# First merge gate's product in four pieces among the last steps of attention; the wait for the attention result at the third merge product

## The chip, the cores and the metric

The kernel runs on one core of a Trainium2 chip. The metric is the device time of one execution in microseconds (us). The kernel of before takes 1987.34 us, the median of three runs (1986.85 to 1989.1).

## The reference, cut to what matters

The program is one step of a trunk of two layers over 512 latent and 128 context tokens, 640 columns in all, with a model width of 1024. In each layer one input projection feeds three mixers side by side: A, a short gated convolution; B, gated linear attention; C, windowed attention with eight heads. Each mixer's result is projected back to the model width, multiplied by a sigmoid gate that is a product of the layer's input, and the three are added:

```
def trunk_layer(x, cond, lw, ctx):
    h = rms_norm(x, norm1_g) * (1 + sc1) + sh1
    (a_b, a_c, a_h, g_q, g_k, g_v, g_r, g_lf, g_lb,
     t_q, t_k, t_v, m_a, m_b, m_c) = split_cols(h @ w_in)
    ...
    z = (jax.nn.sigmoid(m_a) * (y_a @ w_branch[0])
         + jax.nn.sigmoid(m_b) * (y_b @ w_branch[1])
         + jax.nn.sigmoid(m_c) * (y_c @ w_branch[2]))
    x = x + gt1 * (z @ w_out)
```

After that come a second norm and a mixture of experts, which the change does not touch. The product behind the gate of B, `m_b`, needs only `h`; it needs nothing of the attention result `y_c`.

## The kernel before, in words

All five engines run programs written out by hand, in a fixed order, and meet at semaphores. A wait stands in front of one instruction, and everything behind it on that engine waits too.

Every product with a weight is done in three passes: the weight and the activations are each split in a high and a low part (`w_hi`, `w_lo`, `hT_hi`, `hT_lo`), and high by high, high by low and low by high are summed in PSUM. `feature` (line 1831) computes 128 output features by 640 tokens: for each of `nk` chunks of 128 input features, three passes of two matmuls with 320 columns each. With `nk=8` that is 48 matmuls, with `nk=4` 24. Weights ("units") are loaded by SP into six slots, split by POOL (lines 805 and 807) into a ring of three, and used by PE in the order of the list `ORDER`. PE's `feature` waits for the split (`s_split`) and reports the unit as used (`s_used`), which frees the ring place for the unit three later.

Attention works head pair by head pair (`PAIRS` = 4) and in each over five token blocks: scores on PE (line 2086), softmax on DVE and ACT, `turn` (line 2099, transposes of the probabilities into PSUM), a copy to SBUF on ACT (`probs_copy`, line 1096), `weigh` (line 2116, the product with the values), and after the fifth block `take_y` on DVE (lines 1532 to 1536), which takes the result from PSUM banks 4 and 5 and reports `s_yc`. The loop over `STEPS` skews these: in step (p, b) PE does the `weigh` of the block before, the `turn` of block b of pair p-1, and the scores of block b of pair p. A table, `DENSE`, puts a dense unit (Q, mA or yA: queries, the gate of A, the branch of A) into most steps. The last row of steps, (4, 0) to (4, 4), has no scores left, and `DENSE` holds one unit there, yA 7 in step (4, 1).

Then comes the merge loop, n = 0 to 7, one for each 128 output features: mB (the gate of B, 48 matmuls), four small matmuls for the next modulation (`ada_quad`, line 1869), yB (the branch of B, 24), mC (48), `ada_quad` again, yC (24). `merge_pair` puts the four products of one n in turn into three pairs of PSUM banks: for n = 0 mB stands in banks 0 and 1, yB in 2 and 3, mC in 4 and 5. Ahead of the loop PE waits for `s_yb` (B's result) and `s_yc` (attention's result):

```
weigh(PAIRS - 1, PT)
pe.wait_ge(s_yb, SET + (l + 1) * HEADS)
pe.wait_ge(s_yc, SET + (l + 1) * 4)
for n in range(KC):
```

ACT takes each gate's sigmoid out of PSUM (line 1135), DVE multiplies it with the branch (lines 1568 and 1574) and adds. Branch A's part was stored in DRAM by ACT (line 1079) and is loaded again for each n (line 1125).

Of the kernel before, what the change touches and what calls it, by code (L numbers as in the profile page):

```python
# [21 lines left out]
P = 128  # L22

DEPTH, D = 2, 1024
KC = D // P
SAMPLE, PROMPT = 512, 128
TOK = SAMPLE + PROMPT
TILES = TOK // P
# [17 lines left out]
SET = 1  # L46
# [17 lines left out]
PAIRS = AH // KVH  # L64
# [7 lines left out]
STEPS = [(p, b) for p in range(PAIRS + 1) for b in range(TILES)]  # L72
ORDER += [("Q", 0), ("mA", 0), ("yA", 0)] + [DENSE[s] for s in STEPS if s in DENSE]
ORDER += [(w, n) for n in range(KC) for w in ("mB", "yB", "mC", "yC")]
ORDER += [("out", j) for j in (0, 1, 2, 3, 4, 5, 7, 6)]
# [129 lines left out]
def build(nc, a, out_yp, out_ys, out_st, out_ck, out_cv):  # L205
    with ExitStack() as ctx:
# [4 lines left out]
        def sem(name):  # L211
            sems.append(ctx.enter_context(nc.semaphore(name)))
            return sems[-1]
# [200 lines left out]
        def two(i, m=P):  # L414

            return ps[0:m, 2 * i:2 * i + 2, 0:HT]
# [8 lines left out]
        def in_two(ap):  # L425
            return ap.rearrange("p (a n) -> p a n", a=2)
# [20 lines left out]
        s_split, s_used = sem("unit_split"), sem("unit_used")  # L447
# [10 lines left out]
        s_ya, s_yb, s_yc = sem("conv_y_ready"), sem("gla_y_ready"), sem("attn_y_ready")  # L458
        s_kraw, s_rot, s_rope, s_kt, s_kc, s_qc = (sem(n) for n in (
            "attn_raw_copied", "attn_rotated", "attn_roped", "attn_keys_turned", "attn_keys_copied", "attn_prompt_copied"))  # L460
        s_sc, s_sce, s_nm, s_ex, s_p, s_pt, s_pte, s_ao = (sem(n) for n in (
            "attn_scores", "attn_scores_taken", "attn_max", "attn_exp", "attn_probs", "attn_probs_turned", "attn_pT_copied", "attn_out"))
# [73 lines left out]
        def merge_pair(n, i):  # L536

            return (4 * n + i) % 3
# [316 lines left out]
        def _(act):  # L855
# [32 lines left out]
            for l in range(DEPTH):  # L888
# [46 lines left out]
                def used(what, i):  # L935

                    return SET + l * UNITS + UNIT[what, i] + 1
# [162 lines left out]
                stored = 0  # L1100
                for p, b in STEPS:
                    if p:
# [3 lines left out]
                    what, n = DENSE.get((p, b), ("", 0))  # L1106
# [14 lines left out]
                for n in range(KC):  # L1121
                    act.wait_ge(s_zAs, SET + 16 * (l + 1) * KC)
                    if n:
                        act.wait_ge(s_zAu, SET + l * KC + n)
                    act.dma_start(zA[:, :], zA_d[n * P:(n + 1) * P, :]).then_inc(s_zAl, 16)
                    for i, what in enumerate(("mB", "mC")):
                        act.wait_ge(s_used, used(what, n))
                        if n:
                            act.wait_ge(s_zm, SET + (l * KC + n - 1) * 2 + i + 1)
                        else:  # L1130
                            act.wait_ge(s_yc, SET + (l + 1) * 4)
                        if n:

                            act.wait_ge(s_z, SET + l * KC + n)
                        A(in_two(sg[:, i, :]), two(merge_pair(n, 2 * i)), ACT.Sigmoid).then_inc(s_sig, 1)  # L1135
                        if n == KC // 2 and i == 0:
                            store_mod(l, 1)
# [133 lines left out]
        def _(dve):  # L1271
# [24 lines left out]
            for l in range(DEPTH):  # L1296
# [251 lines left out]
                branch_a(0)  # L1548
                for s, (p, b) in enumerate(STEPS):
                    if p < PAIRS:  # L1550
                        scores(p, b)
                    if s and STEPS[s - 1][0] < PAIRS:
                        normalise(*STEPS[s - 1])
                    if b == 0 and p >= 2:
# [261 lines left out]
        def _(pe):  # L1816
# [11 lines left out]

                return ((ex_hi(j), 0), (ex_hi(j), 1), (ex_lo(j), 0))

            def feature(l, what, n, b, act_pair, nk=KC, m=P, chunk0=0):

                u = UNIT[what, n]
                ring = ring_of(u)
                pe.wait_ge(s_split, SET + l * UNITS + u + 1)
                for k in range(nk):
                    for i, (w, h) in enumerate(passes(ring)):
                        for c in range(2):
                            ins = mm(ps[0:m, 2 * b + c, 0:HT], w[:, k * m:(k + 1) * m], act_pair[h][:, chunk0 + k, HT * c:HT * (c + 1)],  # L1839
                                     start=(k == 0 and i == 0), stop=(k == nk - 1 and i == 2))  # L1840
                ins.then_inc(s_used, 1)

            def tokens(l, what, n, act_pair, bank, tile_done=None):

# [27 lines left out]
            hT, yT, zT = (hT_hi, hT_lo), (yT_hi, yT_lo), (zT_hi, zT_lo)  # L1872
# [6 lines left out]
            for l in range(DEPTH):  # L1879
# [5 lines left out]
                if l == 0:  # L1885
# [3 lines left out]
                    for g in range(2):  # L1889
                        for c in range(4):  # L1890
                            r = slice(32 * c, 32 * c + 2)
                            ins = mm(ps[:, 4 * g + c, :], sel[r, g, :], mrow[r, :], start=True, stop=True)
# [20 lines left out]
                for t in range(TILES):  # L1913
# [3 lines left out]
                    for k in range(KC):  # L1917
                        ins = tr(psf[:, 1024 * (2 + t % 2) + k * P:1024 * (2 + t % 2) + (k + 1) * P], hbuf[:, t % 2, k * P:(k + 1) * P], ident)
# [92 lines left out]
                for t in range(TILES):  # L2011
                    ins = tr(psf[:, 3072 + t * P:3072 + (t + 1) * P], tvT[:, t * P:(t + 1) * P], ident)
# [89 lines left out]
                def weigh(p, b):  # L2102

                    n = (l * PAIRS + p) * TILES + b
                    pe.wait_ge(s_pte, SET + n + 1)
                    if b == 0 and p:
                        pe.wait_ge(s_yc, SET + l * PAIRS + p)
                    if b == PT and p + 1 < PAIRS:
                        pe.wait_ge(s_sce, SET + n + TILES + 1)
                    vals = [tv[:, PT, :]] if b == PT else (  # L2110
                        ([tv[:, b - 1, :]] if b > 0 else []) + [tv[:, b, :], cv[:, :]] + ([tv[:, b + 1, :]] if b < PT - 1 else []))
                    for j, v in enumerate(vals):
                        for i in range(KVH):
                            o = HD * i
                            dst = ps[o:o + HD, 4, 0:P] if b == PT else ps[o:o + HD, 5, b * P:(b + 1) * P]
                            ins = mm(dst, v[:, o:o + HD], pT[:, i, j * P:(j + 1) * P], start=(j == 0), stop=(j == len(vals) - 1))
                    if b == PT:
                        ins.then_inc(s_ao, 1)
# [10 lines left out]
                last = ("yA", 0)  # L2129
                for p, b in STEPS:  # L2130
                    q, c = (p - 1, b - 1) if b else (p - 2, PT)
                    if q >= 0:
                        weigh(q, c)
                    if p:
                        turn(p - 1, b)
                    if p < PAIRS:
                        if b == PT and p + 1 < PAIRS:
                            rotate(p + 2)
                        scores(p, b)
                    if (p, b) in DENSE:  # L2140
                        what, n = DENSE[p, b]
                        if last[0] == "Q":
                            pe.wait_ge(s_kraw, SET + l * 5 + last[1] + 2)
                        elif last[0] == "mA":
                            pe.wait_ge(s_sigA, SET + l * KC + last[1] + 1)
                        else:
                            pe.wait_ge(s_zA, SET + l * KC + last[1] + 1)
                        {"mA": gate_a, "yA": branch_a, "Q": q_chunk}[what](n)
                        last = what, n
                weigh(PAIRS - 1, PT)  # L2150


                pe.wait_ge(s_yb, SET + (l + 1) * HEADS)
                pe.wait_ge(s_yc, SET + (l + 1) * 4)
                for n in range(KC):
                    g = (l * KC + n) * 2

                    if n:
                        pe.wait_ge(s_zm, SET + g - 1)
                    feature(l, "mB", n, merge_pair(n, 0), hT)  # L2160
                    if n == 0:
                        pe.wait_ge(s_zA, SET + (l + 1) * KC)
                    ada_quad(l, *merge_quad(n, 0))
                    if n:
                        pe.wait_ge(s_sig, SET + g)
                    feature(l, "yB", n, merge_pair(n, 1), yT, nk=4, chunk0=4)
                    if n:
                        pe.wait_ge(s_zm, SET + g)
                    feature(l, "mC", n, merge_pair(n, 2), hT)
                    ada_quad(l, *merge_quad(n, 1))  # L2170
                    pe.wait_ge(s_sig, SET + g + 1)
                    feature(l, "yC", n, merge_pair(n, 3), yT, nk=4, chunk0=8)
# [79 lines left out]
                for t in range(TILES + 1):  # L2252
                    for i in range(min(t + 1, TILES)):
                        ins = mm(ps[:, 6, t * NE:(t + 1) * NE], tri_b[:, 0:P] if i == t else tri_b[:, P:], Em[:, i, :], start=(i == 0), stop=(i == min(t, TILES - 1)))
# [6 lines left out]
                with pe.Fori(0, now) as r:  # L2261

                    pe.wait_ge(r_hid, SET + (done + r) * NE)
                    for e in range(NE):
                        pe.wait_ge(r_oh, SET + (done + r) * NE + e + 1)
                        for t in range(TILES):
                            ins = mm(ps[:, 4 if e < EARLY else 5, 2 * e:2 * e + 2], onehot[:, e % ONEHOTS, t, :], tok_b[:, t, :], start=(t == 0), stop=(t == TILES - 1))
# [91 lines left out]
```

## Time and profile before

| what | us |
|---|---|
| median of three runs | 1987.34 |
| the profiled execution, own time | 1992.4 |
| its span, first to last instruction | 1990.6 |
| PE busy (89% of the span) | 1771.0 |
| DVE busy (56%) | 1117.6 |
| ACT busy (35%) | 700.2 |
| POOL busy (32%) | 636.9 |

The mean granted TensorE clock is 0.946 of full speed (full speed is 2.4 GHz; the lower level, 0.50 in the rows, is 1.2 GHz). PE is the engine to read first: where it sits idle or runs at the lower level, time is lost unless something else is late there too. Rows of the timeline give the start of a group of like instructions, its length and, in brackets, the time that the engine sat idle ahead of it and what ended that time. Ends of PE's groups are modelled, since matmuls overlap; the starts are the surer figures.

### The profile page before, as it was taken

What the parts mean: (1) busy time and instruction counts of PE and PEld (TensorE: products, weight loads), DVE (VectorE), ACT (ScalarE), POOL (GpSimd) and SP (SyncE); (2) the same over time, 40 slices, a digit from 0 to 9 for tenths busy, and PEclk for the clock granted to TensorE, in tenths of its full rate; (3) what the DMA queues carried; (4) which work ended last, traced back from release to release, by engine and by line L of the source; (5) the groups of instructions that cost most, each with busy time, mean ns of one, the idle gap of its engine ahead of it and who ended that gap; (6) DMA issues with size and microseconds to landing.
All of it is one profiled execution on the core that took longest, in us unless ns stands there. A gap on an engine that the chain in (4) does not pass through costs nothing. (4 is left out here: it accounts for less than half of the span.)

```text
span 1990.6 us, 31482 instructions
## 1 busy us (share of the span) xinstructions
PE 1771.0 (89%) x11735; PEld 1555.7 (78%) x11735; DVE 1117.6 (56%) x1607; ACT 700.2 (35%) x1022; POOL 636.9 (32%) x414
## 2 busy tenths in 40 slices
PE   3899999999899997699749999999989999949990
PEld 0799999888788974577548999998879898737770
DVE  2347775545222335799773677755522322569995
ACT  2233331445100002488643333224430000238883
POOL 2344343322244460111114333442224445201101
PEclk8899999999999999799969999999999999959995
DMA  7322222212355575899772222222215556269984
GB/s 281 84 81 57 69 65 54 77 57 68 94 162 163 164 268 180 309 404 402 302 248 69 61 59 67 59 67 68 62 42 169 164 165 223 95 242 376 402 341 190
DMA packets 259826, 323.93 MB, mean 163 GB/s; under 512 B 45369, under 2 KB 177737, under 8 KB 259697
## 3 DMA queue, kind: packets, MB, share of 16 engines
q1 hardware_dynamic: 231008, 242.26, 37.3%
q10 hardware_dynamic: 21200, 52.65, 7.1%
q0 software_dynamic: 7488, 27.27, 3.6%
q8 instruction: 86, 1.41, 0.3%
q14 instruction: 44, 0.35, 0.1%
HBM read 288.22 MB, written 33.90 MB: 162 GB/s over the span
## 5 line engine op out<-in xcount | busy, mean ns | idle before, releaser
L805 POOL CAST w_hi<-raw 128x1024 fp32r<-128x1024 f32 (+1 forms) x173 | 173.3, 1002 | 838.8 <-PE ps L1839 506.6
L1839 PE MATMUL ps<-hT_hi,w_hi 128*128 128x320 f32 x1728 | 402.8, 314 | 9.9 <-issue 4.0
L1839 PE MATMUL ps<-hT_lo,w_hi 128*128 128x320 f32 x1728 | 396.6, 311 | 0.0
L1839 PE MATMUL ps<-hT_hi,w_lo 128*128 128x320 f32 x1728 | 396.2, 310 | 0.0
L807 POOL TENSOR_TENSOR w_lo<-raw,w_hi 128x1024 fp32r<-128x1024 f32 (+1 forms) x173 | 373.8, 2161 | 25.6 <-issue 1.1
L1839 PEld LDWEIGHTS ps<-hT_hi,w_hi 128*128 128x128 f32 x1728 | 289.6, 189 | 18.8 <-issue 11.5
L1839 PEld LDWEIGHTS ps<-hT_lo,w_hi 128*128 128x128 f32 x1728 | 291.9, 190 | 0.0
L1839 PEld LDWEIGHTS ps<-hT_hi,w_lo 128*128 128x128 f32 x1728 | 291.7, 189 | 0.0
L838 POOL DMA_INDIRECT xg<-h_scratch,sidx x32 | 51.7, 1617 | 357.5 <-PE ps L2282 240.8
L1135 ACT ACTIVATE sg<-ps 128x640 f32<-128x640 f32 x32 | 22.5, 704 | 361.8 <-PE ps L1839 361.8
L1504 DVE SCALAR_TENSOR_TENSOR s_sb<-ps,con 128x384 f32<-128x384 f32 (+2 forms) x80 | 40.8, 551 | 113.4 <-PE ps L2086 113.4
L1574 DVE TENSOR_TENSOR sg<-sg,ps 128x640 f32<-128x640 f32 x16 | 13.1, 822 | 157.3 <-PE ps L1839 157.3
L2291 PE MATMUL ps<-w_hi,xT_hi 128*128 128x512 f32 x192 | 81.1, 423 | 19.6 <-DVE xT_lo L1746 12.3
L1741 DVE TENSOR_TENSOR w_lo<-raw,w_hi 128x1024 fp32r<-128x1024 f32 x80 | 96.1, 1221 | 3.5 <-ACT w_hi L1202 2.5
L1839 PE MATMUL ps<-yT_hi,w_hi 128*128 128x320 f32 x384 | 92.9, 323 | 0.0
L1202 ACT CAST w_hi<-raw 128x1024 fp32r<-128x1024 f32 x80 | 83.5, 1049 | 22.3 <-PE ps L2291 16.2
L1839 PE MATMUL ps<-yT_hi,w_lo 128*128 128x320 f32 x384 | 87.4, 308 | 0.0
L1839 PE MATMUL ps<-yT_lo,w_hi 128*128 128x320 f32 x384 | 87.3, 308 | 0.0
L1839 PEld LDWEIGHTS ps<-yT_hi,w_hi 128*128 128x128 f32 x384 | 62.6, 188 | 30.0 <-ACT sg L1135 25.9
L1568 DVE TENSOR_TENSOR zacc<-sg,ps 128x640 f32<-128x640 f32 x16 | 13.1, 822 | 125.5 <-PE ps L1839 125.5
L1088 ACT ACTIVATE s_sb<-s_sb,small 128x384 f32<-128x384 f32 (+2 forms) x80 | 48.7, 609 | 87.6 <-DVE small L1512 87.6
L2291 PE MATMUL ps<-w_hi,xT_lo 128*128 128x512 f32 x192 | 77.1, 401 | 0.0
(319 smaller groups left out, 3341.4 us busy)
## 6 DMA issues: line engine op xcount, KB each, us to landing
raw<-in_w_in SPq DMA_DIRECT2D x104, 512.0 KB, 4.1
raw<-in_w_ada SPq DMA_DIRECT2D x90, 512.0 KB, 6.6
raw_more<-in_w_exp_down SPq DMA_DIRECT2D x36, 512.0 KB, 10.9
raw<-in_w_exp_gate SPq DMA_DIRECT2D x68, 256.0 KB, 7.9
raw<-in_w_exp_up SPq DMA_DIRECT2D x68, 256.0 KB, 9.8
expert_scratch<-yo ACTq DMA_DIRECT2D x32, 512.0 KB, 6.6
raw_more<-in_w_exp_gate SPq DMA_DIRECT2D x60, 256.0 KB, 8.7
raw_more<-in_w_exp_up SPq DMA_DIRECT2D x60, 256.0 KB, 10.7
```

Of the source, the lines that this page charges most:

```text
L805: nc.gpsimd.tensor_copy(hi[:, 0:n], raw[:, slot, 0:n])
L807: nc.gpsimd.tensor_tensor(lo[:, 0:n], raw[:, slot, 0:n], hi[:, 0:n].bitcast(F32), ALU.subtract).then_inc(s_split, 1)
L838: nc.gpsimd.indirect_dma_start(out=xg[:, e % 2, :], out_offset=None, in_=h2_d, in_offset=bass.IndirectOffsetOnAxis(ap=sidx[:, e:e + 1].bit ...
L1088: A(s_sb[:, i, b, lo_:hi_], s_sb[:, i, b, lo_:hi_], ACT.Exp, bias=a_nm[:, j:j + 1], accum_out=a_rs[:, j:j + 1])
L1135: A(in_two(sg[:, i, :]), two(merge_pair(n, 2 * i)), ACT.Sigmoid).then_inc(s_sig, 1)
L1202: nc.scalar.copy(ex_hi(j), raw_slot(j % EXU)).then_inc(r_hi, 1)
L1504: ins = V.scalar_tensor_tensor(s_sb[:, i, b, lo_:hi_], ps[:, score_bank(i, b), lo_:hi_], float(HD) ** -0.5, strip[:, lo_:hi_], ALU.mult, A ...
L1568: V.tensor_tensor(in_two(zacc[:, :]), in_two(sg[:, 0, :]), two(merge_pair(n, 1)), ALU.mult).then_inc(s_zm, 1)
L1574: V.tensor_tensor(in_two(sg[:, 1, :]), in_two(sg[:, 1, :]), two(merge_pair(n, 3)), ALU.mult).then_inc(s_zm, 1)
L1741: V.tensor_tensor(ex_lo(j), raw_slot(j % EXU), ex_hi(j).bitcast(F32), ALU.subtract).then_inc(r_lo, 1)
L1839: ins = mm(ps[0:m, 2 * b + c, 0:HT], w[:, k * m:(k + 1) * m], act_pair[h][:, chunk0 + k, HT * c:HT * (c + 1)], start=(k == 0 and i == 0), ...
L2291: ins = mm(ps[:, 4 + e % 2, :].rearrange("p (i f) -> p i f", i=2), (xT_hi, xT_lo)[h][:, e % 2, k, :], w.rearrange("p (i k f) -> p i k f", ...
```

## The change

A table `GATE_B` gives four steps of the last row of attention two chunks each of the eight of mB 0. `feature` gets an argument `chunks`: it then runs only those chunks, and reports the unit as used only with the last one. mB 0 is no longer computed at the head of the merge loop. Ahead of the first piece PE waits until all scores are taken (banks 0 and 1 held them). PE's wait for `s_yc` moves from the head of the merge loop to just ahead of mC 0, which writes the banks that `take_y` reads. On ACT the sigmoid of mB 0 waits for `s_rope` instead of `s_yc`; that of mC 0 keeps `s_yc`.

```
+GATE_B = {(PAIRS, 0): range(0, 2), (PAIRS, 2): range(2, 4), (PAIRS, 3): range(4, 6), (PAIRS, 4): range(6, 8)}
...
                         if n:
                             act.wait_ge(s_zm, SET + (l * KC + n - 1) * 2 + i + 1)
+                        elif i:
+                            act.wait_ge(s_yc, SET + (l + 1) * 4)
                         else:
-                            act.wait_ge(s_yc, SET + (l + 1) * 4)
+                            act.wait_ge(s_rope, SET + (l + 1) * 5)
...
-            def feature(l, what, n, b, act_pair, nk=KC, m=P, chunk0=0):
+            def feature(l, what, n, b, act_pair, nk=KC, m=P, chunk0=0, chunks=None):
...
-                for k in range(nk):
+                for k in chunks or range(nk):
...
-                ins.then_inc(s_used, 1)
+                if k == nk - 1:
+                    ins.then_inc(s_used, 1)
...
+                    if (p, b) in GATE_B:
+                        if b == 0:
+                            pe.wait_ge(s_sce, SET + (l + 1) * PAIRS * TILES)
+                        feature(l, "mB", 0, merge_pair(0, 0), hT, chunks=GATE_B[p, b])
                 weigh(PAIRS - 1, PT)
 
 
                 pe.wait_ge(s_yb, SET + (l + 1) * HEADS)
-                pe.wait_ge(s_yc, SET + (l + 1) * 4)
                 for n in range(KC):
...
                     if n:
                         pe.wait_ge(s_zm, SET + g - 1)
-                    feature(l, "mB", n, merge_pair(n, 0), hT)
-                    if n == 0:
+                        feature(l, "mB", n, merge_pair(n, 0), hT)
+                    else:
                         pe.wait_ge(s_zA, SET + (l + 1) * KC)
...
                     if n:
                         pe.wait_ge(s_zm, SET + g)
+                    else:
+                        pe.wait_ge(s_yc, SET + (l + 1) * 4)
                     feature(l, "mC", n, merge_pair(n, 2), hT)
```

On PE, the end of attention in layer 0 before (`con,s_sb` rows are `turn`, `pT` rows are `weigh`, `hT` rows are mB 0; the names in brackets are the semaphores waited for: `attn_y_ready` is `s_yc`, `gla_y_ready` is `s_yb`, `attn_pT_copied` is the copy of the turned probabilities):

```order
L2099 MATMUL ps<-con,s_sb 128x128 [waits attn_pT_copied,attn_probs]
L2099 MATMUL ps<-con,s_sb 128x128 x5
L2116 MATMUL ps<-pT,tv 64x128 [waits attn_pT_copied]
L2116 MATMUL ps<-pT,tv 64x128 x3
L2116 MATMUL ps<-pT,cv 64x128 x2
L2099 MATMUL ps<-con,s_sb 128x128 [waits attn_pT_copied,attn_probs]
L2099 MATMUL ps<-con,s_sb 128x128
L2116 MATMUL ps<-pT,tv 64x128 [waits attn_pT_copied]
L2116 MATMUL ps<-pT,tv 64x128
L1839 MATMUL ps<-hT_hi,w_hi 128x320 [waits unit_split,attn_y_ready,gla_y_ready]
L1839 MATMUL ps<-hT_hi,w_hi 128x320
```

The same place now, from the `turn` of step (4, 3) on:

```order
L2103 MATMUL ps<-con,s_sb 128x128 x5
L1842 MATMUL ps<-hT_hi,w_hi 128x320 [waits unit_split]
L1842 MATMUL ps<-hT_hi,w_hi 128x320
L1842 MATMUL ps<-hT_lo,w_hi 128x320 x2
L1842 MATMUL ps<-hT_hi,w_lo 128x320 x2
L1842 MATMUL ps<-hT_hi,w_hi 128x320 x2
L1842 MATMUL ps<-hT_lo,w_hi 128x320 x2
L1842 MATMUL ps<-hT_hi,w_lo 128x320 x2
L2120 MATMUL ps<-pT,tv 64x128 [waits attn_pT_copied]
```

A piece of 12 matmuls of mB 0 stands between a `turn` and the `weigh` that waits for its copy; the same holds in steps (4, 0), (4, 2) and (4, 4).

On PE, the way from the last `weigh` into the merge loop now (`raw,condT` is the first `ada_quad`, `yT` is yB 0):

```order
L2120 MATMUL ps<-pT,tv 64x128 [waits attn_pT_copied]
L2120 MATMUL ps<-pT,tv 64x128
L1873 MATMUL ps<-raw,condT 2x512 [waits raw_loaded3,raw_loaded4,conv_branch_taken,gla_y_ready]
L1873 MATMUL ps<-raw,condT 2x512 x3
L1842 MATMUL ps<-yT_hi,w_hi 128x320 [waits unit_split]
```

The 48 matmuls of mB 0 that stood between `weigh` and `ada_quad` are gone, and with them the wait for `attn_y_ready`. It stands behind yB 0 now, at the first matmul of mC 0:

```order
L1842 MATMUL ps<-yT_hi,w_hi 128x320 x2
L1842 MATMUL ps<-yT_lo,w_hi 128x320 x2
L1842 MATMUL ps<-yT_hi,w_lo 128x320 x2
L1842 MATMUL ps<-hT_hi,w_hi 128x320 [waits unit_split,attn_y_ready]
L1842 MATMUL ps<-hT_hi,w_hi 128x320
```

Between the last `weigh` and that wait PE now has one `ada_quad` and the 24 matmuls of yB 0. The orders of DVE, POOL and SP are the same as before; on ACT only the semaphore of one wait differs.

## Rows read from the trace of the kernel before

**Rows 1.** Waits of PE, 497 to 527 us: total us, times, longest.
```profile
PE ps L2116 <- ACT pT L1096: 2.5, 3, 1.1
PE ps L1839 <- issue: 2.0, 1, 2.0
```

**Rows 2.** Timeline, layer 0, PE: start us, us, engine, line, [idle before <- releaser].
```profile
497.83 0.88 PE L2099 MATMUL ps<-con,s_sb 128*128 128x128 f32 x6
499.94 0.44 PE L2116 MATMUL ps<-pT,tv 128*64 128x128 f32 x4 [1.24 <-DVE yT_lo L1536]
...
500.75 1.09 PE L2099 MATMUL ps<-con,s_sb 128*128 128x128 f32 x8
501.60 0.54 PE L1839 MATMUL ps<-yT_hi,w_hi 128*128 128x320 f32 x2
...
505.29 0.66 PE L2116 MATMUL ps<-pT,tv 128*64 128x128 f32 x8
...
506.32 1.09 PE L2099 MATMUL ps<-con,s_sb 128*128 128x128 f32 x8
...
508.51 0.66 PE L2116 MATMUL ps<-pT,tv 128*64 128x128 f32 x8 [1.10 <-ACT pT L1096]
...
509.54 0.88 PE L2099 MATMUL ps<-con,s_sb 128*128 128x128 f32 x6
...
511.30 0.66 PE L2116 MATMUL ps<-pT,tv 128*64 128x128 f32 x8 [0.89 <-ACT pT L1096]
...
512.11 0.44 PE L2099 MATMUL ps<-con,s_sb 128*128 128x128 f32 x2
...
513.01 0.44 PE L2116 MATMUL ps<-pT,tv 128*64 128x128 f32 x4 [0.46 <-ACT pT L1096]
515.45 0.87 PE L1839 MATMUL ps<-hT_hi,w_hi 128*128 128x320 f32 x2 [2.00 <-issue]
...
525.45 1.04 PE L1869 MATMUL ps<-raw,condT 128*2 128x512 f32 x8
526.42 0.55 PE L1839 MATMUL ps<-yT_hi,w_hi 128*128 128x320 f32 x2
...
537.17 1.04 PE L1869 MATMUL ps<-raw,condT 128*2 128x512 f32 x8
```

**Rows 3.** Stretches of 2 us, layer 0: length, busy us by engine, PEclk, DMA.
```profile
514.00:516.00 2.00, 0.55 (x2) 0.58 (x3) 1.27 (x4) 0.00 (x0) 0.00 (x0) 0.70 0.25 72
516.00:518.00 2.00, 2.00 (x10) 2.00 (x9) 0.00 (x0) 0.00 (x0) 0.00 (x0) 0.50 0.42 143
...
522.00:524.00 2.00, 2.00 (x16) 2.00 (x15) 0.00 (x0) 0.00 (x0) 0.00 (x0) 1.00 0.00 0
```

**Rows 4.** Timeline, layer 1, PE: the same two places.
```profile
1463.80 0.88 PE L2099 MATMUL ps<-con,s_sb 128*128 128x128 f32 x6
...
1491.42 1.04 PE L1869 MATMUL ps<-raw,condT 128*2 128x512 f32 x8
```

**Rows 5.** Timeline, layer 0: what the head of the merge loop needs from other engines.
```profile
487.38 2.36 POOL L807 TENSOR_TENSOR w_lo<-raw,w_hi 128x1024 fp32r<-128x1024 f32 x1
...
513.49 0.69 DVE L1532 CAST yT_hi<-ps 128x512 fp32r<-128x512 f32 x1 [7.22 <-PE ps L2116]
...
514.82 0.33 ACTq L1125 DMA_DIRECT2D zA<-merge_scratch  x1
...
526.55 1.35 SPq L685 DMA_DIRECT2D raw<-in_w_branch  x2
...
530.11 0.61 POOL L805 CAST w_hi<-raw 128x512 fp32r<-128x512 f32 x1 [21.08 <-DMA raw<-in_w_branch]
```

**Rows 6.** Stretches of 2 us, the wait for the third pair's queries, layers 0 and 1.
```profile
422.00:424.00 2.00, 0.32 (x4) 0.32 (x6) 2.00 (x2) 0.67 (x1) 1.07 (x1) 1.00 0.00 0
...
1388.00:1390.00 2.00, 1.88 (x15) 1.66 (x16) 1.34 (x4) 0.00 (x0) 0.00 (x0) 0.66 0.47 139
1390.00:1392.00 2.00, 2.00 (x9) 2.00 (x9) 1.76 (x6) 0.20 (x1) 0.00 (x0) 0.50 0.00 0
```

## The prediction

> **What bounds the kernel now.** I read the page first: PE is busy for 89% of the span and no other engine for more than 56%, so the question is where PE stands idle or slow around the changed place, and whether anything else is late there. Then PE's waits in the 30 us around the end of attention. The reader is to see that they are few and small: three waits of `weigh` for the copy that ACT makes of the turned probabilities, 2.5 us together, and one of 2.0 us ahead of the merge loop, which the view calls "issue" [rows 1]. That last one is the wait for `s_yc`: DVE begins to take the attention result at 513.49 [rows 5], and PE's first matmul of mB 0 starts at 515.45, 1.96 us later [rows 2]. A fifth wait, of 1.24 us, stands ahead of the `weigh` at 499.94, for the result of the head pair before [rows 2]. The same view of layer 1 gives the same numbers; there the way from `turn` of step (4, 0) to the first `ada_quad` is 1491.42 - 1463.80 = 27.62 us, in layer 0 525.45 - 497.83 = 27.62 us [rows 2, 4]. So I work out layer 0 and double it.
>
> Then the timeline and the granted clock. mB 0 takes 525.45 - 515.45 = 10.00 us [rows 2], and the stretches show why: the clock falls from full to 0.50 within 514 to 516, while PE waits, is 0.50 in 516 to 518, and is back at 1.00 by 522 [rows 3].
>
> **Unit prices, from starts of rows alone.** Let r be one matmul of 320 columns at full clock and c one change between kinds of matmul. yA 7 runs from 501.60 to 505.29: 24r + 2c = 3.69. yB 0 and mC 0 run from 526.42 to 537.17: 72r + 2c = 10.75 [rows 2]. So 48r = 7.06, r = 0.147, c = 0.08. A piece of 12 matmuls costs 12r + 2c = 1.93 us. Eight transposes take 501.60 - 500.75 = 0.85 us, so six take 0.64 and two 0.21. Unbroken at full clock mB 0 would take 7.06 + 0.08 = 7.14 us, so the fallen clock costs 10.00 - 7.14 = 2.86 us.
>
> **The four pieces.** The hole that each falls into is the time from the last transpose to the next `weigh` [rows 2]:
> - (4, 0): 497.83 + 0.64 = 498.47 to 499.94, a hole of 1.47. The piece overruns it by 0.46. What the `weigh` waits for is off PE and not delayed.
> - (4, 2): 506.32 + 0.85 = 507.17 to 508.51, a hole of 1.34; overrun 0.59, sum 1.05.
> - (4, 3): 509.54 + 0.64 = 510.18 to 511.30, a hole of 1.12; overrun 0.81, sum 1.86.
> - (4, 4): 512.11 + 0.21 = 512.32 to 513.01, a hole of 0.69; overrun 1.24, sum 3.10.
>
> In the last three the copy on ACT is released by the `turn` just ahead of it and shifts with that; the piece runs on PE while ACT copies, and the hole keeps its length. So the last `weigh` starts at 513.01 + 3.10 = 516.11. It lasts 0.44, and with no change of more than c behind it the first `ada_quad` starts at about 516.6, not 525.45: **8.85 us earlier per layer**. The same from the other side: 2.00 us of waiting and 10.00 us of mB 0 go from between `weigh` and `ada_quad`, and 3.10 + 0.05 come back. Of the 8.85, 2.86 is the clock and 5.99 are holes now filled.
>
> The added first wait, for all scores to be taken, costs nothing: the scores of the last block lie before the `turn` at 497.83. The split of mB 0's weights isn't late either: its low part ends on POOL at 487.38 + 2.36 = 489.74 [rows 5]. mC 0's split is released by the end of yA 7, 0.46 later than before and 15 us ahead of its new use.
>
> **What is late next.** From `ada_quad` on the new order is the old one, minus the wait.
> - `s_yc` at mC 0: the last `weigh` ends at 516.55, `take_y` adds 1.96, so 518.5. PE needs it behind one `ada_quad` (526.42 - 525.45 = 0.97) and yB 0 (24r + c = 3.6): 516.6 + 0.97 + 3.6 = 521.2. Slack 2.7 us. Behind that wait stand mC 0 and the rest of PE's queue, and DVE and ACT wait for them, so slack below nothing would be paid in full.
> - Branch A's part: ACT stores its last tile behind the last copy, which comes 1.86 later, so its load is issued at 514.82 + 1.9 = 516.7. Taking the nearest transfer, the branch weights, issued at 526.55 and in POOL's hands at 530.11 [rows 5], as an estimate of 3.6 us, it is there at 520.3; DVE adds it after it has multiplied yB 0, so not before 521.2. Slack about 1 us, and what then waits is DVE, not PE. The sigmoid of mB 0 stands behind that load's issue on ACT and follows mB 0's end at about 516.1: in time for yB 0.
> - yC 0's weights: their load is issued at 526.55, right behind the first `ada_quad`, which frees their slot, and POOL's 21.08 us of idleness end with its landing [rows 5]. That chain hangs on PE and moves with it. Both ring and slots of what follows are freed by PE's own uses. So the merge loop, the output product and the experts all move by the gain.
>
> **The sum.** 2 x 8.85 = 17.7 us off the profiled execution: 1992.4 - 17.7 = 1974.7. The median of the runs, 1987.34, is 5 us below the profiled one; the same 17.7 off it gives **1969.6 us** (-0.89%).
>
> **The clock, weighed.** The fall isn't tied to the program alone. In the wait for the third pair's queries PE is busy for 0.32 of the 2.00 us from 422 to 424 in layer 0 and the clock stays 1.00; at the same place in layer 1 it is 0.66 and then 0.50 [rows 6]. By those two stretches, that fall lasts 2 x 0.34/0.50 + 2.0 = 3.4 us and costs half, 1.7, against 2.86 here. Here the clock is low from 516 - 2 x 0.30/0.50 = 514.8 on [rows 3] and works at half for 2 x 2.86 = 5.7 us from 515.45, so to 521.2, 6.4 us in all. So the clock's part per layer lies between nothing (no fall in the timed runs before) and 3.2 (all of the 6.4 on work). I take 2.86, since both layers show it here.
>
> The Trainium skill ("TensorE: Matmul & The Clock Gate", section "What's actually happening") says that the lower clock is the default, lifted by activity, and that the monitor runs freely and isn't reset when a kernel starts. By that rule other executions of before need not have the falls that this one has, and the sum without them would be 12.0 in place of 17.7. The two layers' difference agrees with it; that it varies between executions no trace here shows.
>
> **Rivals.**
> - *The clock's part doesn't come* (a fall stays, or the timed runs had none). For it: [rows 6], and the profiled execution being 5 us longer than the median. Against it: both layers fall here, and with the pieces PE has no hole left over 0.1 us between 498 and the merge loop. Gain 2 x 5.99 = 12.0: 1975.3.
> - *The gain is hidden*: something that doesn't move with PE holds the merge loop at its old place. It would have to use up the slack above, and another 8 us; the nearest candidate, branch A's load, moves 1.9 later and has the least slack. Against it: every releaser I find hangs on PE. Time: 1987.
> - *Slower*: the denser mix makes the clock fall early, at the first piece, and stay low until `ada_quad`. From 498.47 on PE then has 7.72 us of pieces and 10.36 of `weigh`, `turn` and yA 7 (513.45 - 499.94, less the last three holes, 3.15), in all 18.1 at full clock and 36.2 at half: `ada_quad` at 534.6, 9.2 later per layer, 2005.7 in all. It decides from 17.7 us of half clock per layer on (8.85 x 2). Against it: before, with more holes, the clock holds until 514.
> - That the change doesn't do what it says: the order shows pieces and waits where the text puts them.
>
> **How the numbers follow.** Forecast 0.71; clock's part missing 0.20; hidden 0.06; slower 0.03. The range goes from the forecast less 0.7 for two falls at their longest (3.2 in place of 2.86), less a fall elsewhere that comes or goes with the shifted times (1.7), less 1.8 for the runs' spread (1989.1 - 1987.34): 1965.4; up to the first rival with the same 1.7: 1977.0. It leaves the last two rivals out, and some tails. A measurement of this kernel can tell about 0.2%, 4 us, from no change. Faster than that: forecast and first rival, 0.91, plus the half of hidden in which part of the gain is kept, less a tail: 0.92. Same: 0.05. Slower: 0.03.
>
> **What would show it.** In the profile after: from `turn` of step (4, 0) to the first `ada_quad` 18.8 us in both layers (27.62 before); four groups of 12 matmuls with `hT` between `turn` and `weigh` at 0.147 us each; no wait of `weigh` for the copy over 0.1 us; the granted clock 1.00 from there into the merge loop; no wait at mC 0; the waits in the rest of the merge loop as before. A wait of PE for `take_y` at mC 0, a clock of 0.50 in the pieces, or a new wait for yC 0's weights would show it wrong.

## The result, and the profile after

The changed kernel takes 1975.77 us, the median of five runs (1974.37 to 1978.16), against 1989.1 us for the kernel before in the same comparison (five runs, 1986.85 to 1992.83). The ratio is 0.9938, with a 95% interval from 0.992 to 0.9955: faster by 0.62%, some 12 us (13 by the two medians). The profiled execution took 1976.8 us with a span of 1975.0; before it was 1992.4 and 1990.6.

The view of PE's waits over 497 to 530 us, where before had its holes [rows 1], has no row any more, and the same holds for 1455 to 1480, the end of attention in layer 1. The timeline of PE in layer 0 shows what stands there instead (start us, length us, engine, line, operation; a bracket would be idle time):

```profile
498.28 0.88 PE L2103 MATMUL ps<-con,s_sb 128*128 128x128 f32 x6
498.91 0.54 PE L1842 MATMUL ps<-hT_hi,w_hi 128*128 128x320 f32 x2
...
500.83 0.44 PE L2120 MATMUL ps<-pT,tv 128*64 128x128 f32 x4
...
508.06 0.54 PE L1842 MATMUL ps<-hT_hi,w_hi 128*128 128x320 f32 x2
...
509.99 0.66 PE L2120 MATMUL ps<-pT,tv 128*64 128x128 f32 x8
...
511.65 0.54 PE L1842 MATMUL ps<-hT_hi,w_hi 128*128 128x320 f32 x2
...
513.59 0.66 PE L2120 MATMUL ps<-pT,tv 128*64 128x128 f32 x8
...
514.59 0.54 PE L1842 MATMUL ps<-hT_hi,w_hi 128*128 128x320 f32 x2
...
516.52 0.44 PE L2120 MATMUL ps<-pT,tv 128*64 128x128 f32 x4
516.89 1.04 PE L1873 MATMUL ps<-raw,condT 128*2 128x512 f32 x8
517.86 0.56 PE L1842 MATMUL ps<-yT_hi,w_hi 128*128 128x320 f32 x2
...
521.49 0.45 PE L1842 MATMUL ps<-hT_hi,w_hi 128*128 128x320 f32 x2
...
1455.61 0.88 PE L2103 MATMUL ps<-con,s_sb 128*128 128x128 f32 x6
...
1474.23 1.04 PE L1873 MATMUL ps<-raw,condT 128*2 128x512 f32 x8
```

These rows answer to [rows 2]; the last two are layer 1. Each of the four pieces takes 1.92 to 1.94 us (500.83 - 498.91, 509.99 - 508.06, 513.59 - 511.65, 516.52 - 514.59), and the `weigh` behind it starts at once. The way from the `turn` of step (4, 0) to the first `ada_quad` is 516.89 - 498.28 = 18.61 us, where it was 27.62 [rows 2]; in layer 1 it is 1474.23 - 1455.61 = 18.62, where it was 27.62 as well [rows 4]. That is 9.0 us per layer. mC 0 follows yB 0 at 521.49 without a wait: DVE was done with the attention result before, and the other engines at the head of the merge loop show the margins (timeline of ACT, DVE and POOL, as in [rows 5]):

```profile
517.10 0.33 ACTq L1126 DMA_DIRECT2D zA<-merge_scratch  x1
517.52 0.70 ACT L1138 ACTIVATE sg<-ps 128x640 f32<-128x640 f32 x1 [2.29 <-DMA merge_scratch<-ztA]
...
518.58 0.28 DVE L1539 TENSOR_TENSOR yT_lo<-ps,yT_hi 128x128 fp32r<-128x128 f32 x1
...
522.67 1.96 DVE L1574 TENSOR_TENSOR zacc<-zacc,zA 128x640 f32<-128x640 f32 x1
...
521.91 0.61 POOL L806 CAST w_hi<-raw 128x512 fp32r<-128x512 f32 x1 [11.95 <-DMA raw<-in_w_branch]
```

`take_y` ends at 518.9, 2.6 us ahead of mC 0. Branch A's load (`zA`) is issued at 517.10; the transfers of this kind in this stretch land at most 2.9 us after their issue, so it is there by 520.0, and DVE adds it at 522.67. POOL's row is yC 0's split; its idle time of 21.08 us [rows 5] has become 11.95, since what it waits for moved with PE.

The granted clock (last but two of the columns), stretches of 2 us of layer 0:

```profile
512.00:514.00 2.00, 2.00 (x20) 1.81 (x20) 0.00 (x0) 0.73 (x1) 0.00 (x0) 1.00 0.00 0
514.00:516.00 2.00, 2.00 (x22) 1.83 (x17) 0.00 (x0) 0.37 (x1) 0.00 (x0) 1.00 0.14 56
516.00:518.00 2.00, 2.00 (x18) 0.78 (x17) 0.92 (x3) 0.48 (x1) 0.00 (x0) 1.00 0.28 108
```

Before, it was 0.70 and 0.50 here [rows 3]. So 18.0 us are won in the changed place in the profile, 15.6 us by the two profiled spans, and some 12 us by the first comparison of runs. The experiments ask what made up the 18.0, and where the difference went. The "way" below is always the one from the `turn` of step (4, 0) to the first `ada_quad`.

### The profile page after: what moved, and what is told of

It reads as the page before. It is cut to its first block, busy times and chain, and to the rows that moved or that the text cites. A ratio compares the mean times of both kernels' runs of the same rounds, so it can differ in the third digit from the quotient of the medians.

```text
span 1975.0 us, 31486 instructions
## 1 busy us (share of the span) xinstructions
PE 1766.1 (89%) x11735; PEld 1550.7 (79%) x11735; DVE 1121.0 (57%) x1607; ACT 700.2 (35%) x1022; POOL 631.6 (32%) x414
## 4 chain that ended last, share of the span: by engine, by line
PE 72%; DVE 10%; issue 7%; ACT 3%; DMA 2%; DVEq 2%; POOL 2%; POOLq 1%; ACTq 0%; PEldq 0%; SPq 0%
PE ps L1842 45%; PE ps L2300 6%; PE ps L1910 3%; PE ps L1857 3%; PE ps L2318 2%; DVE w_lo L1744 2%; PE ps L2090 2%; PE ps L2120 2%; PE ps L2103 1%; PE ps L1873 1%; POOL w_lo L808 1%; PE ps L1994 1%; DVE xT_lo L1749 1%; DVE x L1600 1%; PE ps L1965 1%
## 5 line engine op out<-in xcount | busy, mean ns | idle before, releaser
L1577 DVE TENSOR_TENSOR sg<-sg,ps 128x640 f32<-128x640 f32 x16 | 13.2, 822 | 153.3 <-PE ps L1842 153.3
L1205 ACT CAST w_hi<-raw 128x1024 fp32r<-128x1024 f32 x80 | 83.6, 1050 | 22.3 <-PE ps L2300 15.8
L2300 PE MATMUL ps<-w_lo,xT_hi 128*128 128x512 f32 x192 | 78.4, 408 | 0.0
```

Source lines behind the costliest of these rows:

```text
L1205: nc.scalar.copy(ex_hi(j), raw_slot(j % EXU)).then_inc(r_hi, 1)
L2300: ins = mm(ps[:, 4 + e % 2, :].rearrange("p (i f) -> p i f", i=2), (xT_hi, xT_lo)[h][:, e % 2, k, :], w.rearrange("p (i k f) -> p i k f", ...
```

## The experiments

**The same kernel again.** No edit.

> The changed kernel once more, unaltered. In its first profile the way on PE from the turn of step (4, 0) to the first ada_quad is 18.6 us in both layers (27.6 before), so 18.0 us are won there, but the profiled executions differ by 15.6 and the medians by 13.3. Theory 'execution' (what is missing hangs on single executions: where the clock falls and rises elsewhere, and how long the gathers between the layers take): the way is 18.6 again, the rest of the stages differ from the first profile by up to 3 us each in either direction, and the median lies 13 to 18 us under the kernel before. Rival 'given back' (a later stage takes back part of it every time): the way is 18.6, and the same stages as in the first profile are late again by the same amounts, the first experts of layer 1 by 2.9 and the way between the layers by 1.8; the median is again about 13 under.

Median 1973.32 us (1971.48 to 1978.1) against 1990.24 for before (20 runs, 1981.93 to 1996.52): ratio 0.991, from 0.9891 to 0.9928. That is 18 us by the ratio and 17 by the medians, within the 13 to 18 of 'execution'; the interval, 14 to 22 us, leaves out the 13 of 'given back'. The way is 18.61 and 18.62 us. But in this profile the first experts of layer 1 and the way between the layers are late again, by 2.7 and 2.1 us against the first profile of before, as 'given back' has it. Whether that is the change's doing is taken up below, with a second profile of before.

**The moved wait alone.** mB 0 stays whole at the head of the merge loop; there PE now waits for the scores to be taken, which have used its banks. ACT's waits for the first two sigmoids change as in the changed kernel (left out here).

```
                 pe.wait_ge(s_yb, SET + (l + 1) * HEADS)
-                pe.wait_ge(s_yc, SET + (l + 1) * 4)
+                pe.wait_ge(s_sce, SET + (l + 1) * PAIRS * TILES)
...
                     if n:
                         pe.wait_ge(s_zm, SET + g)
+                    else:
+                        pe.wait_ge(s_yc, SET + (l + 1) * 4)
                     feature(l, "mC", n, merge_pair(n, 2), hT)
```

> The kernel before with the moved wait alone: mB 0 stays whole at the head of the merge loop, without the wait for the attention result, which stands at mC 0. Theory (the 2.0 us wait is what lets the clock fall): the wait goes and mB 0 takes 7.1 instead of 10.0, so the way from the turn of step (4, 0) to the first ada_quad is 27.6 - 2.0 - 2.9 = 22.8, and the time 2 x 4.8 = 9.7 us under the kernel before. Rival (the three small holes ahead of it are enough for the fall): mB 0 still takes about 10, the way is 25.6, and the time 4 under.

Median 1983.94 us, ratio 0.9959 (0.9943 to 0.9974), 8 us: between the two. The way is 520.62 - 497.83 = 22.79 in layer 0, as the theory has it, and 1483.24 - 1458.93 = 24.31 in layer 1; that makes 4.8 + 3.3 = 8.1 us off the two ways of before. The wait is gone in both, and the stretches of this kernel show that the clock held in layer 0 and fell in layer 1 all the same (timeline of layer 1, then stretches of 2 us of both layers):

```profile
1458.93 0.87 PE L2101 MATMUL ps<-con,s_sb 128*128 128x128 f32 x6
...
1483.24 1.04 PE L1871 MATMUL ps<-raw,condT 128*2 128x512 f32 x8
```

```profile
512.00:514.00 2.00, 1.54 (x14) 1.01 (x11) 0.50 (x1) 0.37 (x1) 0.00 (x0) 1.00 0.28 111
514.00:516.00 2.00, 2.00 (x16) 2.00 (x15) 1.28 (x4) 0.00 (x0) 0.00 (x0) 1.00 0.24 77
...
1474.00:1476.00 2.00, 1.89 (x10) 1.72 (x11) 1.33 (x3) 0.06 (x1) 0.00 (x0) 0.68 0.42 164
1476.00:1478.00 2.00, 2.00 (x9) 2.00 (x9) 0.44 (x2) 0.00 (x0) 0.00 (x0) 0.50 0.45 145
```

So the holes before it (0.5 to 1.1 us, and one of 1.24 further ahead, [rows 2]) can be enough for a fall, and need not be.

**The pieces alone.** The wait for the attention result goes back to the head of the loop, ahead of the first `ada_quad`.

```
                 pe.wait_ge(s_yb, SET + (l + 1) * HEADS)
+                pe.wait_ge(s_yc, SET + (l + 1) * 4)
                 for n in range(KC):
...
-                    else:
-                        pe.wait_ge(s_yc, SET + (l + 1) * 4)
                     feature(l, "mC", n, merge_pair(n, 2), hT)
```

> The changed kernel with the wait for the attention result back at the head of the merge loop, ahead of the first ada_quad: the four pieces alone. The last weigh starts 18.2 us behind the turn of step (4, 0), and from such a start to the next matmul behind the wait it was 2.4 before: the way is 20.7 by either theory, 6.9 us per layer under the kernel before and 2.1 over the changed one. Theory that holes filled before it keep the clock up: yB 0 then takes 3.6, and the time is 14 us under. Rival that a wait of 2.0 us is enough by itself for a fall: yB 0 and mC 0 run at the lower level for some 6 us, and the time is 8 under.

Median 1978.96 us, ratio 0.994 (0.992 to 0.9959), 12 us. The interval, 8.2 to 15.9 us, holds the theory's 14 and leaves out the rival's 8 only just, so the profile decides. The way is 517.71 - 497.03 = 20.68 in layer 0, as expected, and the same in layer 1. The 2.0 us wait is there again, ahead of `ada_quad`, and the clock stays up through it in both layers (waits of PE, then stretches of 2 us):

```profile
PE ps L1873 <- issue: 2.0, 1, 2.0
```

```profile
516.00:518.00 2.00, 0.29 (x4) 0.14 (x8) 1.53 (x4) 0.70 (x1) 0.00 (x0) 1.00 0.53 155
518.00:520.00 2.00, 2.00 (x17) 1.32 (x10) 0.00 (x0) 0.00 (x0) 0.00 (x0) 1.00 0.02 9
...
1470.00:1472.00 2.00, 0.76 (x8) 0.14 (x8) 1.06 (x3) 0.53 (x1) 0.00 (x0) 1.00 0.56 164
1472.00:1474.00 2.00, 2.00 (x16) 1.79 (x13) 0.00 (x0) 0.00 (x0) 0.00 (x0) 1.00 0.04 8
```

A wait of this length by itself was not enough for a fall here.

**The clock alone.** Before, with 12 matmuls more in each layer in the time of the wait; they compute two chunks of mB 0 that mB 0 then computes again (`fill` is `feature` without the report that the unit is used).

```
+                pe.wait_ge(s_sce, SET + (l + 1) * PAIRS * TILES)
+                fill(l, "mB", 0, merge_pair(0, 0), hT, 2)
                 pe.wait_ge(s_yc, SET + (l + 1) * 4)
```

> The kernel before, with 12 matmuls more in each layer between the last weigh and the wait for the attention result: the first two chunks of mB 0 are computed there once extra, into the banks that mB 0 then overwrites. They take 1.9 of the 2.0 us that PE waits there, so nothing moves but the clock. Theory (the clock's part of the gain is 2.9 per layer): mB 0 takes 7.1 instead of 10.0, the way is 24.8, and the time 5.7 under the kernel before. Rival (the fall comes from the small holes or is a matter of chance): mB 0 takes about 10 and the time is the same within 0.1%.

In the profile exactly the theory: the way is 521.71 - 496.90 = 24.81 in layer 0 and 1488.52 - 1463.70 = 24.82 in layer 1, 2.8 us less than 27.62, and the clock is 1.00 (timeline of layer 0, then stretches of both layers):

```profile
496.90 0.88 PE L2109 MATMUL ps<-con,s_sb 128*128 128x128 f32 x6
...
521.71 1.04 PE L1879 MATMUL ps<-raw,condT 128*2 128x512 f32 x8
```

```profile
514.00:516.00 2.00, 2.00 (x14) 1.74 (x13) 0.42 (x2) 0.00 (x0) 0.00 (x0) 1.00 0.47 160
516.00:518.00 2.00, 2.00 (x16) 2.00 (x15) 0.00 (x0) 0.00 (x0) 0.00 (x0) 1.00 0.01 4
...
1480.00:1482.00 2.00, 1.99 (x14) 1.73 (x13) 1.15 (x4) 0.00 (x0) 0.00 (x0) 1.00 0.22 70
```

By the runs it is unclear: median 1986.74 us, ratio 0.9988, from 0.9971 to 1.0005. 5.7 us (0.9971) is the edge of that interval, and no change is in it as well.

**The kernel before again.** No edit.

> The kernel before once more, unaltered: how much of the difference between two profiles and two medians belongs to the execution. Theory 'execution': the time is the same as before's within 0.2%, and in the profile the clock falls again ahead of mB 0 in at least one layer (way 27.6 there), while the single fall in the wait for the third pair's queries and those in the first experts stand at other places than in the first profile, the stages around them differing by up to 3 us. Rival (the falls belong to the program): the same falls at the same places, all stages within 0.5 us of the first profile.

Median 1988.17 us against 1991.02 (17 runs), ratio 0.9991 (0.9973 to 1.0008), so no difference, with runs from 1982.26 to 1999.75. The clock fell ahead of mB 0 in both layers again, but not for the same time: the way is 523.50 - 497.31 = 26.19 in layer 0 and 1491.34 - 1463.90 = 27.44 in layer 1. Layer 0 of this execution, beside [rows 2] and [rows 3]:

```profile
497.31 0.88 PE L2099 MATMUL ps<-con,s_sb 128*128 128x128 f32 x6
...
523.50 1.04 PE L1869 MATMUL ps<-raw,condT 128*2 128x512 f32 x8
```

```profile
514.00:516.00 2.00, 1.07 (x4) 1.10 (x5) 0.83 (x2) 0.00 (x0) 0.00 (x0) 0.63 0.33 76
516.00:518.00 2.00, 2.00 (x10) 2.00 (x9) 0.00 (x0) 0.00 (x0) 0.00 (x0) 0.52 0.23 88
518.00:520.00 2.00, 2.00 (x15) 2.00 (x15) 0.00 (x0) 0.00 (x0) 0.00 (x0) 1.00 0.00 0
```

The clock is back by 518, where it was 522 in the first profile. Against 24.8 without a fall, the fall cost 1.4 us here and 2.8 there. Of the two theories each holds in part. Most falls of the first profile stand at their places again, so they belong to the program in good part; but the clock now falls in layer 0 too in the wait for the third pair's queries (0.59 and 0.56 from 422 to 426; before it stayed at 1.00, [rows 6]) and once more in layer 1's experts, which take 2.7 us longer.

**The changed kernel a third time.** No edit.

> The changed kernel a third time. By the sum on record 17.7 under the kernel before (ratio 0.9911); the two earlier measurements gave 0.9938 and 0.9910. Theory 'execution': near 0.991 to 0.993, the way 18.6 in both layers. Rival 'given back': 0.9938 or above.

Median 1972.63 us against 1991.02 (17 runs): ratio 0.991, from 0.9887 to 0.9933, 18 us. That is as 'execution' has it; the 0.9938 of 'given back' lies outside the interval. The way is 18.6 in both layers.

With three profiles of the changed kernel and two of before, the stages behind the change can be compared (us, worked out from first and last starts; "experts" is from the first to the last transpose of expert rows, "gap" from there to the first transpose of layer 1):

| execution | way, layer 0 | way, layer 1 | experts 0 | gap | experts 1 |
|---|---|---|---|---|---|
| before | 27.6 | 27.6 | 155.2 | 53.4 | 153.2 |
| before again | 26.2 | 27.4 | 155.9 | 54.4 | 155.9 |
| changed | 18.6 | 18.6 | 155.7 | 55.2 | 156.0 |
| changed again | 18.6 | 18.6 | 153.3 | 55.5 | 155.9 |
| changed, third | 18.6 | 18.6 | 155.7 | 55.5 | 155.5 |

The 2.8 us that layer 1's experts seem to lose by the change (153.2 to 156.0) are not its doing: before took 155.9 in its other profile. What the difference goes with can be read in the granted clock. In the ten profiles there are twenty passes through the experts. Seven have no second fall some 14 to 20 us behind their first transposes and take 153.0 to 153.4 us; thirteen have one and take 155.2 to 156.1. The gap does not go with the change either. It is 53.4 and 54.4 before and 55.2 to 55.5 changed; but with the same pieces it is 53.0 (the pieces alone) and 53.8 and 52.9 (the two kernels below), and without them 53.8 (the moved wait alone) and 55.4 (the clock alone).

**The same means at three other holes.** The changed kernel still waits in each layer for DVE ahead of a rotation (1.39 us), ahead of scores (1.8) and ahead of a `weigh` (1.48).

```
+FIRST = {(0, PT), (2, 0)}
...
                 for s, (p, b) in enumerate(STEPS):
+                    if b == 0 and p == 3:
+                        take_y(p - 2)
                     if p < PAIRS:
                         scores(p, b)
...
                         turn(p - 1, b)
+                    if (p, b) in FIRST:
+                        gate_a(DENSE[p, b][1], chunks=range(0, 2))
                     if p < PAIRS:
```

The rest of each of the two gates follows at its old place (`chunks=range(2, KC)`), and DVE does `branch_a` ahead of `rope`.

> The changed kernel, with the same means at the three other holes of attention in each layer. Step (0, 4): two chunks of mA 2 ahead of the rotation, which waits 1.39 us for DVE. Step (2, 0): two chunks of mA 4 ahead of the scores, which wait 1.8 us for the third pair's queries; for that DVE takes branch A of n = 3 (0.82 us) ahead of the rotation of these queries. Step (3, 0): DVE takes the attention result of the second pair (1.9 us) ahead of its work on the scores, since weigh waits 1.48 us for it in (3, 1). Theory (PE bounds this stretch, so what fills a hole is won): 1.39 - 0.16 for the first, 1.8 - 0.8 - 0.16 for the second, 1.48 for the third, 3.5 per layer, 7 us under the changed kernel. Rival (DVE, busy for most of these stretches, is behind these holes and only moves them): the holes come back one or two steps later, and the time is within 2 us of the changed kernel.

Median 1963.72 us (1959.81 to 1969.97) against 1991.02: ratio 0.9874, from 0.985 to 0.9899. That is 25 us under before, and 7 us under the changed kernel by the ratios (9 by the medians), as expected. The intervals of the two kernels (0.985 to 0.9899 and 0.9887 to 0.9933) overlap a little, but of the five runs here only one lies above the fastest of the changed kernel's six (1967.36). PE's waits in attention, first of the changed kernel's third profile, layer 0:

```profile
PE ps L2090 <- DVE qT L1498: 1.8, 1, 1.8
PE ps L2120 <- DVE yT_lo L1539: 1.5, 1, 1.5
PE ps L2057 <- DVE s_sb L1507: 1.4, 1, 1.4
```

and of this kernel, layer 0:

```profile
PE ps L2093 <- DVE qT L1499: 1.2, 1, 1.2
PE ps L1845 <- DVE ztA L1546: 0.4, 1, 0.4
```

4.7 us of waits have become 1.6 in layer 0, and 4.5 have become 1.6 in layer 1; 1.2 us stay at the queries, and 0.4 are new. The time of the stretch shows that the holes are not only moved. From the first transpose of layer 1 to the `turn` of step (4, 0) it was 1455.90 - 1013.34 = 442.56 us in the changed kernel's third profile (first two rows) and is 1443.51 - 1004.47 = 439.04 here (last two), 3.5 less, the forecast for a layer:

```profile
1013.34 1.94 PE L1922 MATMUL ps<-con,hbuf 128*128 128x128 f32 x8 [38.98 <-DVE hbuf L1290]
...
1455.90 0.87 PE L2103 MATMUL ps<-con,s_sb 128*128 128x128 f32 x6
```

```profile
1004.47 1.94 PE L1925 MATMUL ps<-con,hbuf 128*128 128x128 f32 x8 [37.23 <-DVE hbuf L1291]
...
1443.51 0.88 PE L2106 MATMUL ps<-con,s_sb 128*128 128x128 f32 x6
```

**Two of the three.** Without the middle edit.

> As the run before it, without the middle one (the scores of step (2, 0) stay ahead of mA 4, and DVE's order there as it was). Theory: 1.39 - 0.16 + 1.48 = 2.7 per layer, 5.4 us under the changed kernel, and the waits for DVE's s_sb in front of the rotation and for yT_lo in front of weigh are gone from PE's waits, that for qT stays. Rival: the holes come back later, within 2 us of the changed kernel.

Median 1967.67 us, ratio 0.9891 (0.987 to 0.9911): 5 us under the changed kernel by the medians of that comparison, 4 by the ratios. The waits are 1.8 (the queries, which stays as the theory says) and 0.4 in layer 0, and the stretch of layer 1 takes 439.7 us, 2.8 under the changed kernel, where 2.7 were expected. By the runs alone it is less clear: the interval overlaps with the changed kernel's, and with that of the three-hole kernel, which is ahead by about what the middle hole should give.

## Why the prediction was right

The forecast was 1969.6 us, from a sum of 17.7. The first comparison gave 1975.8 us, near the upper end of the range, and 12 us; the two others gave 18 and 18 by their ratios.

- *The pieces.* Unit price 1.93 us each, measured 1.92 to 1.94. The way was to be 18.8 us and is 18.6 in every profile of the changed kernel; 8.85 us per layer were worked out and 9.0 measured. Single edits give 6.9 (pieces alone, 27.6 - 20.7) and 3.3 to 4.8 (wait alone). Both contain the clock; counted once, 6.9 + 4.8 - 2.8 = 8.9.
- *Holes and clock.* 5.99 for holes and 2.86 for the clock. Keeping the clock alone gave 2.8 in the profile, which shows that term for the execution it was read from. It isn't fixed: in another execution of before the fall cost 1.4 in one layer. That other executions need not have the falls of the first was left open in the prediction; the second profile of before shows it. The prediction worked out 6.4 us for the low clock; the stretches put it at 6.8 in the first profile (the clock is 0.59 in the one from 520 to 522, so low to about 521.6) and 3.4 in the second.
- *What is late next.* Nothing: no wait at mC 0 and none for yC 0's weights; `take_y` had 2.6 us to spare, forecast 2.7, and branch A's load 2.7 where about 1 was forecast. So the rival that the gain is hidden did not come.
- *That everything behind moves by the gain.* About so by the later medians; in a single pair of profiles, no. The stages behind vary by 2 to 3 us from one execution to the next, in before as well, and no stage is late with the change in all profiles that have the pieces.
- *The size by the runs.* The interval of the first comparison, 9 to 16 us, holds the 12.0 of the first rival and leaves out the 17.7 of the sum; those of the two others, 14 to 22 and 13 to 22, hold 17.7 and leave out 12.0. So the first time by itself spoke for the rival, and only the profiles and the later runs show that the clock's part came. What was taken too narrowly is the kernel before: three runs gave 1987.34 and a spread of 1.8 us upwards; its 54 runs on record go from 1981.9 to 1999.75 with a mean of 1990.0. The 17 runs of the changed kernel have a mean of 1974.2. Taken together as one sample that is 15.8 us, by an estimate from their spread within 2 us. It lies nearer to the 26.2 + 27.4 - 2 x 18.6 = 16.4 us that the second profile of before gives for the changed place than to the 18.0 of the first; how long the clock is low in an average execution of before, two profiles can't say.
- *Slower.* The clock never fell inside the pieces in any of the three profiles.

## What to carry to other kernels

Work that needs nothing of a chain of small dependent steps belongs into that chain's holes, cut into pieces of about the length of a hole. A piece that overruns its hole (here 1.93 us in holes of 0.7 to 1.5) costs only its changes of operation, 0.16 us here, as long as it is work that has to be done anyway on the engine that bounds the stretch. Put a wait at the first instruction that needs it (here, the one that overwrites the banks), not at the head of a loop. When profiles are compared stage by stage, profile the unchanged kernel twice first.

## What the runs showed of the hardware that was not expected

The clock's fall follows neither one gap nor the program alone. A single wait of 2.0 us with dense work on both sides left it at 1.00 in both layers (the pieces alone). The holes without that wait (three of 0.5 to 1.1 us, and one of 1.24 ahead of them) brought a fall in one of two layers in the moved wait alone, and in none of two with the wait filled (the clock alone). Holes and wait together brought one in all four layers of the two profiles of before, and with neither there was none in any layer of the changed kernel's three.

The same code fell to 0.50 for two different lengths in two executions of before. In the wait for the third pair's queries the three profiles of the changed kernel show a fall in layer 0, in layer 1, and in layer 0. In layer 1's experts PE stands idle for 2.69 us, some 14 to 18 us behind their first transposes. The granted clock there, first in before:

```profile
1790.00:1792.00 2.00, 0.00 (x0) 0.00 (x0) 1.91 (x2) 2.00 (x3) 1.69 (x1) 1.00 0.73 277
1792.00:1794.00 2.00, 1.41 (x6) 1.19 (x7) 2.00 (x3) 0.69 (x1) 0.00 (x0) 1.00 0.79 261
```

in the same kernel's other execution:

```profile
1792.00:1794.00 2.00, 0.00 (x0) 0.00 (x0) 1.91 (x2) 2.00 (x3) 1.68 (x1) 1.00 0.16 58
1794.00:1796.00 2.00, 1.63 (x4) 1.35 (x5) 2.00 (x3) 0.47 (x1) 0.00 (x0) 0.63 0.96 299
```

and in the changed kernel, right behind the pause:

```profile
1776.00:1778.00 2.00, 2.00 (x6) 1.61 (x5) 1.83 (x4) 0.05 (x1) 0.00 (x0) 0.50 0.99 377
```

In the first the clock stays at 1.00 through the pause; in the two others it falls behind the same pause. This is the fall that goes with 153 or 156 us for the experts.
